# Expert weights laid out by partition, ten weight buffers in a ring, and half of the register loads moved between the experts

## The diff under test

Host code lays every part out as 128 partitions of 4096 consecutive values (16 KB), where a partition's values lay in runs of 512 values (gate and up) or 1024 values (down). Parts go round ten buffers in one ring, part 3 * e + w in buffer (3 * e + w) % 10; the tenth buffer is the space of x1, which is free when x1 is stored. TensorE reads eight of its fifteen register loads before the slot matmuls as before, and each of the others at the start of the expert before the one whose first unit it gives.

```diff
--- before.py
+++ after.py
@@ -340,7 +340,8 @@
         assert rt + 330 + NE * (MOST - 2) <= O_TMP + 7168
 
         mw_at = [SLAB * (slab_no[("bra",)] % NSLAB), SLAB * (slab_no[("brb",)] % NSLAB), O_QB, O_QB + SLAB,
-                 SLAB * (slab_no[("wo", 0)] % NSLAB), SLAB * (slab_no[("wo", 1)] % NSLAB), O_F, O_QB + 2 * SLAB, O_TMP + N_TMP - SLAB]
+                 SLAB * (slab_no[("wo", 0)] % NSLAB), SLAB * (slab_no[("wo", 1)] % NSLAB), O_F, O_QB + 2 * SLAB, O_H, O_TMP + N_TMP - SLAB]
+        NMW = len(mw_at)
         assert O_QB + 3 * SLAB <= 33792 and rt + 330 <= O_TMP + N_TMP - SLAB
         mw = [view(i, SLAB) for i in mw_at]
         hx = [view(O_TMP + QUART * j, QUART) for j in range(2)]
@@ -584,7 +585,7 @@
         weights_ready, at_pos_ready, unit_w_ready = (sem(n) for n in "weights_ready at_pos_ready unit_w_ready".split())
         xb_ld = sem("xb_ld")
         gx_ld = [sem(f"gate_half_loaded{g}") for g in range(2)]
-        w_ld = [sem(f"expert_part_loaded{i}") for i in range(9)]
+        w_ld = [sem(f"expert_part_loaded{i}") for i in range(NMW)]
         gate_up_used, down_used = sem("gate_up_used"), sem("down_used")
         wr_ld, tables_zero = sem("wr_ld"), sem("tables_zero")
         hx_ld, g2_ld, y_st = ([sem(f"{n}{j}") for j in range(2)] for n in ("rows_loaded", "scale_loaded", "rows_added"))
@@ -672,10 +673,9 @@
 
             def expert_part(e, w):
 
-                k = 3 * (e % 3) + w
+                k = (3 * e + w) % NMW
                 src = a["w_exp_down"][0, ORDER[e]] if w == 2 else a["w_exp_gu"][ORDER[e], w]
-                sp.dma_start(mw[k].rearrange("p (k n) -> p k n", k=4 if w == 2 else KD),
-                             src.rearrange("(k p) n -> p k n", p=P)).then_inc(w_ld[k], 16)
+                sp.dma_start(mw[k], src).then_inc(w_ld[k], 16)
 
 
             sp.wait_ge(merge_read, 1)
@@ -688,16 +688,18 @@
             expert_part(2, 0)
             sp.wait_ge(e_in, 1)
             expert_part(2, 1)
+            sp.wait_ge(x1_st, 16 * NT)
+            expert_part(2, 2)
             sp.wait_ge(slots_ready, 1)
             sp.wait_ge(h2_st[0], 48)
             sp.wait_ge(h2_st[1], 32)
             sp.wait_ge(hx_ld[0], 16)
             sp.wait_ge(unit_w_ready, 1)
-            expert_part(2, 2)
-            for e in range(3, NE):
-                for w, part_used in enumerate((gate_up_used, gate_up_used, down_used)):
-                    sp.wait_ge(part_used, e - 2)
-                    expert_part(e, w)
+            expert_part(3, 0)
+            for m in range(NMW, 3 * NE):
+                before = m - NMW
+                sp.wait_ge(down_used if before % 3 == 2 else gate_up_used, before // 3 + 1)
+                expert_part(m // 3, m % 3)
 
             def hold(sm, val):
                 sp.wait_ge(sm, val)
@@ -2110,8 +2112,9 @@
                 last = mm(b[:, 0:NE], ones_b, sel_b[:, t, :], start=(t == 0), stop=(t == NT - 1))
             filled("cnt", last)
             pe.wait_ge(firsts_ready, 1)
+            EARLY = 9
             firsts = [0] + [nc.tensor.value_load(unit_0[0:1, e:e + 1], min_val=2 * e, max_val=UNITS - 2 * (NE - e))
-                            for e in range(1, NE)]
+                            for e in range(1, EARLY)]
             pe.wait_ge(entries_ready, 1)
             b = may_fill("slots")
             for c in range(2 * NT):
@@ -2158,10 +2161,13 @@
                 last.then_inc(down_full, 1)
 
             def parts(e):
-                return [mw[3 * (e % 3) + w].rearrange("p (k n) -> p k n", k=4 if w == 2 else KD) for w in range(3)]
+                return [mw[(3 * e + w) % NMW].rearrange("p (k n) -> p k n", k=4 if w == 2 else KD) for w in range(3)]
+
+            def part_wait(e, w):
+                pe.wait_ge(w_ld[(3 * e + w) % NMW], 16 * ((3 * e + w) // NMW + 1))
 
             def last_down(u, e):
-                pe.wait_ge(w_ld[3 * (e % 3) + 2], 16 * (e // 3 + 1))
+                part_wait(e, 2)
                 hold(hidT_done, u)
                 hold(yj_ready, u + 1)
                 down(parts(e)[2])
@@ -2179,11 +2185,14 @@
             pe.wait_ge(hx_ready, 1)
             turn_x()
             for e in range(NE):
+                if EARLY <= e + 1 < NE:
+                    firsts.append(nc.tensor.value_load(unit_0[0:1, e + 1:e + 2], min_val=2 * e + 2,
+                                                       max_val=UNITS - 2 * (NE - e - 1)))
                 if e == NE - 1:
                     n = nc.tensor.value_load(unit_n[0:1, e:e + 1], min_val=2, max_val=MOST + 1)
                     firsts.append(firsts[e] + n)
                 for w in range(2):
-                    pe.wait_ge(w_ld[3 * (e % 3) + w], 16 * (e // 3 + 1))
+                    part_wait(e, w)
                 unit(firsts[e], e, e - 1 if e else None)
                 with pe.Fori(firsts[e] + 1, firsts[e + 1]) as u:
                     unit(u, e, e)
@@ -2225,6 +2234,8 @@
     given["b_router"] = np.ascontiguousarray(inputs["b_router"][ORDER])
     gate_up = [np.asarray(given.pop(n))[0].reshape(NE, D, 2, 2, P) for n in ("w_exp_gate", "w_exp_up")]
     given["w_exp_gu"] = np.ascontiguousarray(np.stack(gate_up, 4).transpose(0, 2, 1, 3, 4, 5)).reshape(NE, 2, D, 4 * P)
+    given["w_exp_gu"] = by_partition(given["w_exp_gu"], KD).reshape(NE, 2, P, SLAB)
+    given["w_exp_down"] = by_partition(given["w_exp_down"], 4).reshape(1, NE, P, SLAB)
     k = np.asarray(given.pop("cache_idx_k"))[0].reshape(DEC_B // 2, 2, PAST, HD)
     given["cache_idx_kT"] = np.ascontiguousarray(k.transpose(1, 3, 0, 2)).reshape(P, DEC_B // 2 * PAST)
     k = np.asarray(given.pop("cache_a_k"))[0]
```

## What the kernel has to compute

```python
def grouped_moe(h, w_router, b_router, w_gate, w_up, w_down):
    ...
    y = jnp.zeros_like(hf)
    for e in range(N_EXPERTS):
        hidden = jax.nn.silu(hf @ w_gate[e]) * (hf @ w_up[e])
        y = y + gates[:, e:e + 1] * (hidden @ w_down[e])
    return y.reshape(b, t, d)
```

## Baseline

| | us |
|---|---|
| median of 3 runs | 1118.8 (1118.19 to 1122.3) |
| profiled execution, its own time | 1114.54 |
| its span in the profile | 1112.7 |
| TensorE busy | 1001.7 (90%) |
| VectorE / ScalarE / GpSimd busy | 380.9 / 229.1 / 254.8 |

### Profiler output for the unedited kernel

The page is one execution under the profiler, slowest core; times in us unless marked ns, Lnnn a source line. Parts: engine busy times, 40 slices in busy tenths (PEclk is TensorE's granted clock), DMA queues, the critical chain, the costliest instruction groups (busy, mean ns, idle before and its releaser), DMA issues.

```text
span 1112.7 us, 23212 instructions
## 1 busy us (share of the span) xinstructions
PE 1001.7 (90%) x9004; PEld 603.9 (54%) x9009; DVE 380.9 (34%) x927; ACT 229.1 (21%) x478; POOL 254.8 (23%) x351
## 2 busy tenths in 40 slices
PE   5999999998988978899999998991699999998995
PEld 4445764455754655577677763441455555554552
DVE  4000838976757744200000002337222222121221
ACT  5011222016654424200000001111111011011110
POOL 1000110211000000030000001001266566565665
PEclk9999999999989999999999999995699999999998
DMA  9543544327020048870040009219399999999963
GB/s 383 219 161 118 212 177 195 118 85 259 1 76 1 2 151 303 250 233 10 1 151 1 0 1 351 86 42 394 127 358 375 376 375 374 379 371 378 373 214 62
DMA packets 80341, 215.50 MB, mean 194 GB/s; under 512 B 6525, under 2 KB 16813, under 8 KB 76546
## 3 DMA queue, kind: packets, MB, share of 16 engines
q1 hardware_dynamic: 63424, 179.12, 43.0%
q0 software_dynamic: 16816, 35.18, 11.2%
q10 hardware_dynamic: 18, 0.04, 0.0%
HBM read 198.85 MB, written 15.46 MB: 193 GB/s over the span
## 4 chain that ended last, share of the span: by engine, by line
PE 72%; DMA 12%; DVE 6%; ACT 4%; issue 4%; SPq 1%; POOL 0%; POOLq 0%; DVEq 0%; ACTq 0%
PE ps L2030 12%; PE ps L2143 11%; PE ps L1709 10%; DMA mem<-in_w_exp_gu 8%; PE ps L2041 6%; PE ps L2155 5%; PE ps L2085 4%; PE ps L1737 3%; PE ps L1756 3%; DMA mem<-in_w_in_qa 2%; PE ps L1832 2%; PE ps L1670 2%; DMA mem<-in_x_sample 1%; ACT mem L997 1%; PE ps L2136 1%
## 5 line engine op out<-in xcount | busy, mean ns | idle before, releaser
L2143 PE MATMUL ps<-mem 128*32 128x256 f32 x3072 | 178.7, 385 | 9.6 <-DMA mem<-in_w_exp_gu 8.5
L2030 PE MATMUL ps<-mem 128*128 128x320 f32 x512 | 139.2, 432 | 1.1 <-DVEq L1390 1.1
L2143 PEld LDWEIGHTS ps<-mem 128*32 128x32 f32 x3072 | 98.5, 111 | 73.2 <-issue 13.7
L2030 PEld LDWEIGHTS ps<-mem 128*128 128x128 f32 x512 | 97.2, 190 | 41.7 <-issue 1.3
L1709 PE MATMUL ps<-mem 128*128 128x512 f32 (+1 forms) x320 | 113.3, 514 | 1.8 <-ACT mem L957 0.9
L773 POOL TENSOR_TENSOR mem<-mem 128x320 f32<-128x320 f32 x16 | 13.8, 860 | 380.4 <-DVEq L1426 380.4
L2155 PE MATMUL ps<-mem 128*32 128x256 f32 x1536 | 92.8, 382 | 1.4 <-DVE mem L1602 1.4
L1709 PEld LDWEIGHTS ps<-mem 128*128 128x128 f32 x320 | 54.1, 190 | 58.6 <-issue 58.6
L839 POOL DMA_INDIRECT out_y<-mem x48 | 76.9, 1602 | 37.7 <-issue 22.9
L1423 DVE TENSOR_TENSOR mem<-mem,ps 128x320 f32<-128x320 f32 x32 | 15.6, 487 | 192.8 <-PE ps L2041 192.8
L2085 PE MATMUL ps<-mem 128*128 128x512 f32 x160 | 72.3, 608 | 2.1 <-POOL mem L773 2.1
(11 more groups left out here) (304 smaller groups left out, 1195.0 us busy)
## 6 DMA issues: line engine op xcount, KB each, us to landing
mem<-in_w_exp_gu SPq DMA_DIRECT2D x32, 2048.0 KB, 26.0
mem<-in_w_exp_down SPq DMA_DIRECT2D x16, 2048.0 KB, 23.9
mem<-in_w_ada SPq DMA_DIRECT2D x12, 2048.0 KB, 12.6
mem<-in_cache_b_kT SPq DMA_DIRECT2D x8, 1024.0 KB, 6.8
mem<-in_cache_b_v SPq DMA_DIRECT2D x8, 1024.0 KB, 9.7
mem<-in_w_in_gl SPq DMA_DIRECT2D x4, 2048.0 KB, 14.1
mem<-in_w_out SPq DMA_DIRECT2D x2, 2048.0 KB, 10.3
out<-mem POOLq DMA_DIRECT2D x10, 256.0 KB, 2.3
```

The source lines that it names most:

```text
L2030: last = mm(b[:, 0:320], w[:, k, P * (m % 4):P * (m % 4) + P], hT[:, k, 320 * h:320 * h + 320], start=(k == 0), stop=(k == KD - 1))
L2143: last = mm(bank(1)[UNIT * h:UNIT * h + UNIT, 0:2 * P], x_, parts(e)[h // 2][:, k, 2 * P * (h % 2):2 * P * (h % 2 + 1)], start=(k == 0), s ...
```

## Expected

The prediction took TensorE as the limit in the expert stage, at 6.09 us a unit of 32 rows. It summed 8.5 + 1.4 + 3.65 - 2.5 = 11 us, so 1118.8 - 11 = 1107.8 us, range 1102 to 1120.

## Timing with the edit

Slower: a run takes 6.3% more time than it did.

The change makes the kernel slower: 1189.67 us (median of 4 runs, 1185.97 to 1195.06) against 1119.02 us, a ratio of 1.0626 (95% interval 1.0586 to 1.0666). The profiled execution took 1190.24 us, its span is 1188.4 us, 75.7 us more than before.

The account below looks back on a forecast made before the run.

Parts of the forecast that it names:

- TensorE stops for weights 8.5 us and loses 1.4 us at slow matmuls after a stop: Expert stage, from about 790 us: four weight stops cost 8.5 us, slow gate and up matmuls 1.4 us; all returns.
- The stream gains speed from longer pieces: Weight stream: 372 GB/s under 2 and 4 KB runs, adaLN weights 423; after 810 us some 30 us less stream.
- The forecast's own way to slower: Expert stage: 16 KB pieces stretch row gathers from 5.9 to about 10 us; about 1138 us; slower held 0.15 likely.
- the slow case: Row gathers delayed by 16 KB pieces, 1 us lost in each of some thirty units, about 1138 us; slower 0.15.
- One more 2 MB load overlaps the first gathers: At the first gathers, which have about 3 us of slack, one more weight load overlaps them; charged 0.5 us.
- Register loads: 3.65 us back: TensorE's queue before the slot matmuls: of 13.0 us for fifteen loads, 3.65 us lie on the chain and go.
- 2 us charged for the seven that move: Between experts: seven moved register loads cost 6.1 us if wholly exposed; 2 us charged since TensorE's queue runs ahead.
- The price of a load: TensorE's queue: fifteen register loads cost 13.0 us, taken as 0.87 us each.

## Review

### Why the prediction was wrong

The forecast was 1107.8 us, 11 us faster, and the change came out 70.7 us slower. The main cause: pieces of 16 KB per partition. With the ring and the register loads but the old layout the kernel took 1110.61 us, with the new layout alone 1193.84 us, and with the whole change and each load cut into 4 KB pieces 1104.77 us. The same sixteen DMA engines carry the weights and GpSimd's small transfers, and the small ones land later the larger the weight pieces are; with 16 KB pieces the three transfers that GpSimd makes for a unit (the gather of its rows, the gather of the values that scale its results, the add into out_y) no longer fit into the 6.09 us that TensorE needs for it, and units came 8.2 us apart while weights flowed. That a small packet waits for one whole piece at a time is inferred from these times, not seen packet by packet.

The step of the prediction that failed: its sum charged nothing for GpSimd's transfers in the expert stage having to share the engines with longer pieces. It put 0.5 us on one early load and left the rest to a case held 15% likely. In its place the runs showed 49.9 us of new waits of TensorE, 22.3 us of slower matmuls after them and a first unit 11.9 us late.

- **TensorE stops for weights 8.5 us and loses 1.4 us at slow matmuls after a stop; the layout and the ring give all of it back.** The stops did vanish, and with 4 KB pieces the stage from the first unit to the end fell from 319.3 to 308.9 us, 10.4 us, about the 9.9 that were forecast. With 16 KB pieces the same faster stream made a new wait of 49.9 us, at the down matmuls.
- **The stream gains speed from longer pieces, 372 to 423 GB/s.** This was read from the start of the kernel, where GpSimd's queue took 3.6% of the engines' time against 23% in the expert stage. It was right as a rate (411 GB/s from 770 to 790 us in the changed kernel) and failed as a price: while weights flow there, the add into out_y lands after 11.1 us and the scale gather issued behind it mostly after 12 to 13 us, where the same add takes 3.8 us once the weights are done.
- **The forecast's own way to slower: 10 us for a row gather, near the 12.2 us that a row buffer has, 1138 us in the end, 15% likely.** The mechanism was this one, its size was not. It counted one transfer, the row gather, with eight rows per queue. A unit has three transfers, row gather, add and scale gather, issued by GpSimd one behind the other. After the last weights that queue took 1955 packets in 49 us, that is in 8 units of 6.1 us, or 15 packets to a unit on each of the sixteen engines. At 26 GB/s an engine (417 GB/s, which the fuller slices of the stream reach, over sixteen) a 16 KB piece lasts 0.63 us: an estimate of 15 * 0.63 = 9.4 us of waiting to a unit if one piece goes ahead of each packet, more than 6.09. Measured were 8.2 us to a unit where weights flow most of the time. The row gather (7.2 us, less than the 10 feared) set the pace less often than the last of the three, the scale gather: from 760 us on they make 10.7% and 34.9% of the chain that ended last. The same estimate gives 4.7 us for 8 KB and 2.3 us for 4 KB, both under 6.09, yet 8 KB lost 17 us and 4 KB nothing. The estimate leaves out the packets' own time: those 1955 kept the engines busy for 33.6% of the 49 us, 2.1 us a unit. With it 8 KB comes to 6.8 us a unit, over 6.09, and 4 KB to 4.4, under it; the adds were measured 6.8 us apart with 8 KB and 6.1, TensorE's own pace, with 4 KB.
- **TensorE's clock.** Nothing of it was in the slow case. Most of the new stops, 12 of 14, are followed by slow matmuls (32 down matmuls in 3.56 instead of 1.86 us in one case); the mean granted clock of the stage fell from 0.98 to 0.91, which is a mixture of the two levels, 2.4 and 1.2 GHz. It made 22.3 us of the stage's 63.8 us. With 8 KB pieces, where 15 stops took 19.9 us in all, only two were followed by slow matmuls.
- **One more 2 MB load overlaps the first gathers, 0.5 us.** What was overlooked lay earlier: the input load for the residual, issued together with the first weights, landed in 26.97 instead of 15.83 us, and the first unit began 11.9 us late. With 16 KB pieces in the first ten parts alone the kernel took 1129.0 us, 17.0 us more than with none, and nearly all of that before the first unit.
- **Register loads: 3.65 us back, 2 us charged for the seven that move.** The gain is right in size where the pieces are small: with the ring, the moved loads and the old layout the first unit began at 790.2 us in place of 793.4, 3.2 us earlier, though no run moved the register loads alone. With 16 KB pieces it was not had in full: 1.75 us of that wait were left on the chain. The charge was not needed, since TensorE shows no wait for the moved loads between the experts. The price of a load was read too high: the wait of 13.0 us that was divided by fifteen began 2.8 us before VectorE had written the numbers to be loaded, so 10.1 us, about 0.7 us a load.

The Trainium skill, DMA: Bandwidth & Descriptors, section Queues, rings and completion order, says that each DMA engine goes round between queues and changes only when a whole packet is done. The trace agrees as far as it goes: the hardware queue fell from 63424 to 28608 packets, by 34816, which is 32 * 128 * 7 + 16 * 128 * 3, so every 16 KB run counts as one packet in the profile; that the engine changes queues nowhere else is not seen in it directly.

### What to carry to other kernels

A load stream's piece size is a price that others pay: count the small packets that must pass beside it in one period, all transfers of that queue together, times the duration of one piece, add the packets' own time, and hold the sum against the period. Read the gain from longer pieces at the place where they will run, not where little competes. Here 4 KB gave part of the rate (385 GB/s against 375 before) and left TensorE without a stop for weights.

### What was not expected of the hardware

- The time depends on the piece from one end to the other: 1112.0, 1104.8, 1136.0 and 1189.7 us for 2, 4, 8 and 16 KB of the same bytes at the same places, with an optimum inside. (2 and 4 KB ran on different chips, where the kernel before took 1118.6 and 1117.7 us.)
- The register loads themselves seem to take longer beside 16 KB pieces. From the moment VectorE has written the numbers to the first slot matmul, fifteen loads took 10.1 us before and 12.8 us with the new layout alone; eight took 8.2 us in the changed kernel, where with the old layout the matmuls waited for VectorE and no longer for the loads. Why was not tried.
